# Last mixing block of a hybrid encoder layer: the MLP input's reciprocals taken on token rows, and four smaller reorderings

## The chip, the cores and the metric

The kernel runs on one core of one Trainium2 chip. The metric is the device time of one launch in microseconds (us); three launches were timed. The engines are TensorE (PE in the profile, PEld for its weight loads), VectorE (DVE), ScalarE (ACT), GpSimd (POOL) and SyncE (SP, which here only starts transfers). Each works through its own list of instructions in order, and waits on semaphores that the other engines raise.

## The reference, cut to what matters

One layer over 2048 prompt frames and 32 frames of a running stream, all in float32. The hidden state `h` is the input plus a mixing sub-layer; the MLP follows on its RMS norm.

```python
x_n = rmsnorm(x, norm_mix_g)
q, k, v, u, gate = split(x_n @ w_in)           # 512 | 128 | 128 | 512 | 512 columns
attn = sink_attend(q, k, v, band_mask, sinks)  # chunks of 64, window of 128, a learned sink per head
lru = gelu(gate) * rglru(causal_conv4(u))
h = x + concat(attn, lru) @ w_out
hn = h * rsqrt(mean(h * h, axis=-1) + EPS) * norm_ffn_g
y = rmsnorm(h + square(relu(hn @ w_up)) @ w_down, final_norm_g)
```

The change touches `hn` for the first 696 tokens, that is the mean of squares per token, its root, the reciprocal, and the product with `h` and `norm_ffn_g`; the rest of it moves work without changing what is computed.

## The kernel before, in words

Data lies transposed: channels on the 128 partitions, tokens along the free dimension. Every float32 operand of a large product is split into a high part in the float32r format (made by ScalarE) and a low part, the rest (made by VectorE), and three matmuls are issued in place of one.

**Mixing blocks.** Tokens go in five blocks: the first of 288 (256 prompt frames and the 32 of the stream), then three of 448 in a hardware loop, then a last one of 448 that is written out by itself. In each block TensorE does 14 units of the input projection (u = 0 to 13: four of `u`, four of `gate`, k, v, four of q), 24 matmuls each. Beside them run the convolution, the gates and the recurrence on VectorE, ScalarE and GpSimd. Then come rounds, one per chunk of 64 frames (seven in a block of 448): scores, a bound on the logits (`bound`, VectorE), exponentials (`exps`, ScalarE), the reciprocal of their sum (`share`, VectorE), the product with it (GpSimd), a transpose (`transpose_p`, TensorE), and the product with v (`attend`). Between the rounds stand the 16 halves of the output projection (`out_half`): halves 0 to 7 take the recurrent rows of `w_out`, halves 8 to 15 the attention rows. VectorE adds each half to the residual (`take_out`), which also frees the PSUM bank for the half after next.

**Order of VectorE in a block** (lines 1612 to 1713): for each unit u it takes the result out of PSUM (`take_z`, line 1472), makes the low part of the weights of unit u + 3 (`next_split`, line 1429; from unit 12 on of u + 2), then the recurrence's work for that u. At u = 12 of the first block it sets the sinks (line 1596, eight small instructions); at u = 12 of every block it copies the recurrence's last column (`carry`, line 1665, in the first block one more copy, line 1667); at u = 12 and 13 of the last block it takes two reciprocals of 128x348 (`inverse`, line 1536). The low parts of the recurrent rows (`mix_lo`, line 1672) stand at the end of u = 13 in the first and last block, and at the end of u = 11 and 13 in the loop.

**The hand-over to the next block.** During halves 8 to 15, in four couples, VectorE also makes the next block's input low parts (`low_x`, line 1440; eight chunks c = 0 to 7). In the last couple it does `take_out` of halves 14 and 15, then the low weights of the next block's units 1 and 2, then `low_x` of chunks 5, 6, 7. TensorE's unit 0 of the next block waits chunk by chunk for them. The last `take_out` also starts SyncE's store of the block's second half of `h` (line 803).

**The MLP's input norm before.** In the last block SyncE loads `h` of the first 696 tokens back once all stores have landed (line 778), GpSimd squares and sums it over the eight channel chunks into `sums` (lines 921 to 932), ahead of its own two products for the recurrence (`ix`, line 960). After unit 8 TensorE multiplies `sums` by a matrix of ones (`sum_all2`, lines 2005 and 2006), so that all 128 partitions hold each token's total; ScalarE takes the root of 128x696 (line 1063), VectorE the two reciprocals. Later `normalise0` (line 1544) multiplies the four quarters of `h`, which SyncE has loaded anew (lines 784 and 787), by gain and reciprocal: four instructions of 128x348 each after rounds 3, 4, 5 and 6.

**After the blocks** comes the MLP, 96 units of seven products each in three groups of 696 tokens, which takes two thirds of the time. Neither its order nor its instructions are touched.

A hand-written order rules all of this; there is no planner. What sets the order around the change is each engine's list, quoted here for VectorE at u = 12 and for one round.

```python
if blk.last and u >= 12:
    inverse(0, u - 12)
...
for r in range(rounds):
    share(blk, r)
    if r + 1 < rounds:
        bound(blk, r + 1)
    if r % 2 == 1:
        next_split(blk, Z1 + r // 2)
    take_out(blk, r + 1)
    if r:
        attn_low(blk, r - 1)
    if blk.last and r >= 3:
        normalise0((0, 3, 2, 1)[r - 3])
```

Of the kernel before, what the change touches and what calls it, by code (L numbers as in the profile page):

```python
# [24 lines left out]
F32 = mybir.dt.float32  # L25
# [217 lines left out]
def build_program(nc, x_prompt, x_sample, cache_k, cache_v, state_conv, state_lru, norm_mix_g, w_in, attn_sinks,  # L243
# [4 lines left out]
    with ctx:  # L248
# [166 lines left out]
        share_done = sem("share_done")  # L415
# [9 lines left out]
        sum2_all, std2_done = sem("sum2_all"), sem("std2_done")  # L425
        norm0, hq_sq, hq_sum = sem("norm0"), sem("hq_sq"), sem("hq_sum")
# [131 lines left out]
        def sq_tile():  # L558
            return sq[:, :, :].rearrange("p r n -> p (r n)")[:, 0:TB]

# [440 lines left out]
        def _(act):  # L1001
# [122 lines left out]

            def mix_block(blk):
# [4 lines left out]
                for u in range(Z1):  # L1130
# [4 lines left out]
                    if u == 1 and blk.first:  # L1135
# [4 lines left out]
                          .then_inc(cache_copied, 1)  # L1140
                    if u < LT:
# [23 lines left out]
                    if u == 9 and blk.last:  # L1165
                        deviation2(0)
# [23 lines left out]
                    if u in blk.highs:  # L1190
# [3 lines left out]
                                             ACT.Copy).then_inc(lru_hi, 1)  # L1194
                exps(blk, 0)
# [225 lines left out]
        def _(dve):  # L1421
# [76 lines left out]
            def bound(blk, r):  # L1498
# [3 lines left out]
                sk, minus = (sink_s[m, t, :] if qn == SAMPLE else sink[m, t, :] for t in range(2))  # L1502
                dve.wait_ge(scores_ready, blk.before(7, 5) + r + 1)
# [34 lines left out]
            def normalise0(k):  # L1538

                x, h = hn_slot(k), int(k >= 2)  # L1540
                dve.wait_ge(hn_in[k], 16)
                g = V_GFFN + 4 * (k in (1, 2))
                for c in range(4):
# [46 lines left out]
            def set_sinks():  # L1590

                dve.wait_ge(const_in, 5 * 16)
                for hh in range(2):
                    s8 = sink8[:, :].rearrange("p (a h) -> p a h", h=2)
                    for t, sign in enumerate((1.0, -1.0)):
                        nc.vector.tensor_scalar(sink[hh * HEAD:(hh + 1) * HEAD, t, :], s8[hh * HEAD:(hh + 1) * HEAD, :, hh],
                                                sign, None, ALU.mult)
                        nc.vector.tensor_scalar(sink_s[hh * SAMPLE:(hh + 1) * SAMPLE, t, :],
                                                s8[hh * SAMPLE:(hh + 1) * SAMPLE, :, hh], sign, None, ALU.mult)

            def mix_block(blk):
# [4 lines left out]
                for u in range(Z1):  # L1606
# [5 lines left out]
                    if u == 12 and blk.first:  # L1612
                        set_sinks()
# [56 lines left out]
                    for h in [h for h in range(2) if blk.lows[h] == u]:  # L1670
                        dve.wait_ge(lru_hi, blk.before(2) + h + 1)
                        nc.vector.tensor_tensor(mix_lo[:, 4 + 2 * h:6 + 2 * h, 0:n], tiles(rt, n)[:, 2 * h:2 * h + 2, :],
                                                mix_hi.bitcast(F32)[:, 4 + 2 * h:6 + 2 * h, 0:n], ALU.subtract).then_inc(lru_lo, 1)
# [3 lines left out]
                for r in range(rounds):  # L1677
                    share(blk, r)
                    if r + 1 < rounds:
                        bound(blk, r + 1)  # L1680
                    if r % 2 == 1:
# [4 lines left out]
                    if blk.last and r >= 3:  # L1686
                        normalise0((0, 3, 2, 1)[r - 3])
# [580 lines left out]
```

## Time and profile before

| what | us |
|---|---|
| median of 3 launches | 2032.01 |
| lowest and highest | 2028.29, 2033.16 |
| the profiled execution, its own time | 2031.35 |
| its span, first to last instruction | 2029.5 |
| busy in the span: PE / DVE / ACT / POOL | 1951.0 / 1582.7 / 1087.2 / 423.4 |
| mean granted TensorE clock | 0.988 of full |

The span is 1.85 us shorter than the profiled execution's time, and that time is 0.66 us below the median. In the profile the first block lies at 0 to 137 us, the three loop blocks at 137 to 272, 272 to 407 and 407 to 541, the last block at 541 to 688, the MLP after that. A row of a timeline gives start, duration, engine, line, operation, tiles and shapes, and in brackets how long the engine had been idle before it and what released it. `x4` stands for four instructions merged into one row.

### The profile page before, as it was taken

The page shows a single profiled execution, that of the slowest core. Times are in us where ns is not written, and L with a number is a line of the kernel's source. Part 1 is how long each engine was busy: PE and PEld are TensorE (multiplying, and loading weights), DVE is VectorE, ACT ScalarE, POOL GpSimd, SP SyncE. Part 2 cuts the span into 40 slices and gives each one's busy share as a digit, 9 for nine tenths or more (in the row PEclk, how much of TensorE's full clock was granted, in tenths as well). Part 3 has the DMA queues.
Part 4 walks back from the last instruction along what each step waited for, and adds up shares of the span by engine and source line. Part 5 has one row for each costly group of instructions (what it writes and reads, how often), then busy time and mean ns, then how long its engine had stood idle before and what let it go on. Part 6 is the DMA issues. An engine that isn't in the chain of part 4 may idle for free.

```text
span 2029.5 us, 34143 instructions
## 1 busy us (share of the span) xinstructions
PE 1951.0 (96%) x11697; PEld 1857.0 (92%) x11697; DVE 1582.7 (78%) x2251; ACT 1087.2 (54%) x2063; POOL 423.4 (21%) x370
## 2 busy tenths in 40 slices
PE   6889999999998899999999899999999999999997
PEld 6788888888886799999999899999999899999997
DVE  6869789688798878798888877687778877677776
ACT  6565665765564555555556555444445544444443
POOL 2439557477493001000000101000000100000000
PEclk9999999999998999999999999999999999999999
DMA  6787796876864798678868876567758855555553
GB/s 188 219 235 218 218 282 198 256 239 209 262 203 150 248 294 256 221 226 260 262 221 263 276 224 204 178 191 234 224 181 257 268 175 175 174 178 175 174 176 122
DMA packets 368592, 442.17 MB, mean 218 GB/s; under 512 B 24641, under 2 KB 298593, under 8 KB 368449
## 3 DMA queue, kind: packets, MB, share of 16 engines
q1 hardware_dynamic: 366560, 434.64, 69.3%
q0 software_dynamic: 1888, 5.67, 0.8%
q8 instruction: 83, 1.36, 0.3%
q14 instruction: 61, 0.49, 0.1%
HBM read 346.00 MB, written 94.32 MB: 217 GB/s over the span
## 4 chain that ended last, share of the span: by engine, by line
PE 80%; DVE 10%; ACT 3%; issue 2%; POOL 2%; DMA 2%; SPq 1%; DVEq 0%; ACTq 0%; POOLq 0%
PE results L2163 21%; PE scores_a L2163 15%; PE tail L2163 15%; PE results L1932 12%; PE aux L2163 9%; PE scores_a L1932 4%; DVE hn_lo L1577 1%; DVE w_lo L1429 1%; PE aux L2048 1%; DMA hacc<-h_scratch 1%; DVE xc L1655 1%; PE tail L1983 1%; ACT prob L1103 1%; PE tail L1972 1%; DVE w_lo L1587 1%
## 5 line engine op out<-in xcount | busy, mean ns | idle before, releaser
L1092 ACT ACTIVATE w_hi<-w_raw 128x512 fp32r<-128x512 f32 (+1 forms) x424 | 299.6, 729 | 336.8 <-PE results L2163 160.8
L1587 DVE TENSOR_TENSOR w_lo<-w_raw,w_hi 128x512 fp32r<-128x512 f32 (+1 forms) x424 | 341.7, 824 | 24.9 <-ACT w_hi L1092 24.6
L2163 PE MATMUL results<-hn_hi,w_hi 128*128 128x348 f32 x576 | 187.6, 326 | 6.2 <-ACT held L1336 1.9
L1009 ACT ACTIVATE w_hi<-raw 128x1024 fp32r<-128x1024 f32 x110 | 116.0, 1059 | 133.2 <-PE results L1932 101.3
L2163 PE MATMUL results<-hn_lo,w_hi 128*128 128x348 f32 x576 | 185.7, 322 | 0.0
L2163 PE MATMUL results<-hn_hi,w_lo 128*128 128x348 f32 x576 | 185.6, 322 | 0.0
L1429 DVE TENSOR_TENSOR w_lo<-raw,w_hi 128x1024 fp32r<-128x1024 f32 x110 | 154.2, 1406 | 35.9 <-ACT w_hi L1009 35.8
L2163 PE MATMUL scores_a<-hn_hi,w_hi 128*128 128x348 f32 x480 | 157.2, 328 | 0.1
L2163 PE MATMUL scores_a<-hn_hi,w_lo 128*128 128x348 f32 x480 | 155.9, 325 | 0.0
L2163 PE MATMUL scores_a<-hn_lo,w_hi 128*128 128x348 f32 x480 | 155.7, 324 | 0.0
L985 POOL DMA_DIRECT2D out<-hid_raw x8 | 4.4, 553 | 613.2 <-DVE hid_raw L1762 613.0
L1809 DVE TENSOR_TENSOR hcur<-tail,hcur 128x696 f32<-128x696 f32 x96 | 84.7, 882 | 59.7 <-PE tail L2163 59.4
L1932 PE MATMUL results<-xg_hi,w_hi 128*128 128x448 f32 (+1 forms) x320 | 119.9, 375 | 11.7 <-DVE xg_lo L1440 10.8
L2163 PE MATMUL aux<-hid_hi,w_hi 128*128 128x348 f32 x384 | 124.2, 324 | 2.8 <-issue 2.0
L1932 PE MATMUL results<-mix_hi,w_hi 128*128 128x448 f32 (+1 forms) x320 | 119.7, 374 | 6.5 <-DVE hacc L1531 3.1
L2163 PE MATMUL tail<-hid_hi,w_hi 128*128 128x348 f32 x384 | 123.5, 322 | 1.2 <-DVE hcur L1809 1.2
L2163 PE MATMUL results<-hid_lo,w_hi 128*128 128x348 f32 x384 | 123.7, 322 | 0.0
L2163 PE MATMUL results<-hid_hi,w_hi 128*128 128x348 f32 x384 | 123.6, 322 | 0.0
L2163 PE MATMUL tail<-hid_lo,w_hi 128*128 128x348 f32 x384 | 123.5, 322 | 0.0
L2163 PE MATMUL tail<-hid_hi,w_lo 128*128 128x348 f32 x384 | 123.5, 322 | 0.0
L2163 PE MATMUL aux<-hid_hi,w_lo 128*128 128x348 f32 x384 | 123.5, 322 | 0.0
L2163 PE MATMUL aux<-hid_lo,w_hi 128*128 128x348 f32 x384 | 123.5, 322 | 0.0
(301 smaller groups left out, 5866.5 us busy)
## 6 DMA issues: line engine op xcount, KB each, us to landing
w_raw<-s_raw SPq DMA_DIRECT2D x120, 512.0 KB, 4.0
w_raw<-in_w_up SPq DMA_DIRECT2D x144, 256.0 KB, 4.0
w_raw<-in_w_down SPq DMA_DIRECT2D x144, 256.0 KB, 3.5
w_lo<-s_scratch SPq DMA_DIRECT2D x72, 512.0 KB, 4.3
w_hi<-s_scratch SPq DMA_DIRECT2D x144, 256.0 KB, 3.5
raw<-in_w_in SPq DMA_DIRECT2D x70, 512.0 KB, 5.1
s_raw<-xrow SPq DMA_DIRECT2D x46, 512.0 KB, 5.7
s_scratch<-w_lo SPq DMA_DIRECT2D x36, 512.0 KB, 5.3
```

Of the source, the lines that this page charges most:

```text
L1009: nc.scalar.activation(like_unit1(w_hi[w_slot(n % U1)], n % U1), raw_unit1(n % U1), ACT.Copy).then_inc(w_hi_done, 1)
L1092: nc.scalar.activation(ring(w2_hi, u, ks[0], len(ks)), raw_slots(u, ks[0], len(ks)), ACT.Copy)\
L1103: nc.scalar.activation(prob[m, t, a, 0:nk], scores_of(r, m)[:, a, 0:nk], ACT.Exp, scale=SCALE, bias=soft[m, t, 1, a:a + 1], accum_out=soft ...
L1429: nc.vector.tensor_tensor(like_unit1(w_lo[w_slot(m)], m), raw_unit1(m), like_unit1(w_hi[w_slot(m)].bitcast(F32), m), ALU.subtract).then_in ...
L1577: nc.vector.tensor_tensor(hn_lo[:, k, :, :], hn_source(k), hn_hi.bitcast(F32)[:, k, :, :], ALU.subtract)\
L1587: nc.vector.tensor_tensor(w2_lo[u.s][:, PHYS[ks[0]]:PHYS[ks[0]] + len(ks), :], raw_slots(u, ks[0], len(ks)), ring(w2_hi.bitcast(F32), u, k ...
L1655: ins = nc.vector.tensor_tensor_scan(x, tiles(av, n)[:, j, o:o + m], tiles(ix, n)[:, j, o:o + m], start, ALU.mult, ALU.add)
L1809: nc.vector.tensor_tensor(x, bank2(u, k), x, ALU.add).then_inc(acc_done, 1)
L1932: last = nc.tensor.matmul(out, wt, x(kx), start=(start and i == 0 and part == 0), stop=(stop and i == len(ks) - 1 and part == 2))
L1972: last = nc.tensor.transpose(banks[4][0:nk, a * P:a * P + 2 * qn], prob[0:2 * qn, r % 2, a, 0:nk], ident[0:2 * qn, 0:2 * qn])
L1983: last = nc.tensor.matmul(banks[5][m, 0:4 * qn], vrow[0:nk, r, m], pT[0:nk, r % 2, 2 * kv:2 * kv + 2, 0:2 * qn], start=True, stop=True)
L2163: last = nc.tensor.matmul(out, w, x, start=start and part == 0, stop=stop and part == 2, skip_group_check=True)
```

## The change

- Reciprocals on token rows. After unit 8 of the last block TensorE now makes the six columns `row2(0)`, 116 tokens each, of the sums over channels (`rows_sum2`, six matmuls of one column); ScalarE takes the root of 116x6 (`rows_deviation2`, at u = 9); VectorE takes its reciprocal at the end of u = 10; ScalarE at u = 11 scales six identity blocks by it (`rows_diagonal2`); TensorE spreads them over all partitions with six matmuls of 116 columns in the middle of unit 13 (`rows_spread2`); ScalarE copies the result into `sums` ahead of the first exponentials (`inverse_rows2`). The sum over two 128x348 tiles, the root of 128x696 and the two reciprocals of 128x348 go.
- The 16 instructions of `normalise0` are spread over rounds 2 to 6 as 2, 1, 3, 1, 3, ahead of the round's split, and the last six stand after the split that follows the rounds. Its order of quarters stays 0, 3, 2, 1.
- At the hand-over the low parts of chunks 5, 6, 7 stand between `take_out` of halves 14 and 15, ahead of the two splits.
- The sinks are set by ScalarE at u = 1 of the first block, with a semaphore that VectorE waits for once.
- The copies of `carry` stand at u = 13, behind `mix_lo`.
- In the loop blocks the first transposes of the next block's input are cut in two, one half before and one half after the last `transpose_p`.

```diff
+            def rows_deviation2():
+                act.wait_ge(rows2, 1)
+                nc.scalar.activation(row2(0), aux[0:YR, 0, 0:YT], ACT.Sqrt, scale=1.0 / D, bias=eps_t[0:YR, 0:1]).then_inc(row2_std, 1)
+            def rows_diagonal2():
+                act.wait_ge(row2_inv, 1)
+                for r in range(YT):
+                    nc.scalar.activation(diag2(r), ident[0:YR, 0:YR], ACT.Copy, scale=row2(1)[:, r:r + 1]).then_inc(diag2_done, 1)
+            def inverse_rows2():
+                act.wait_ge(sum2_all, 1)
+                nc.scalar.activation(sums[:, :, :], tail[:, :, 0:NH], ACT.Copy).then_inc(std2_done, 1)
...
                     if u == 9 and blk.last:
-                        deviation2(0)
+                        rows_deviation2()
+                    if u == 11 and blk.last:
+                        rows_diagonal2()
...
+                if blk.last:
+                    inverse_rows2()
                 exps(blk, 0)
...
-                    if u == 12 and blk.first:
-                        set_sinks()
...
-                    if blk.last and u >= 12:
-                        inverse(0, u - 12)
-                    if u == 12:
+                    if blk.last and u == 10:
+                        dve.wait_ge(row2_std, 1)
+                        nc.vector.reciprocal(row2(1), row2(0)).then_inc(row2_inv, 1)
+                    for h in [h for h in range(2) if blk.lows[h] == u]:
+                        dve.wait_ge(lru_hi, blk.before(2) + h + 1)
+                        nc.vector.tensor_tensor(mix_lo[:, 4 + 2 * h:6 + 2 * h, 0:n], tiles(rt, n)[:, 2 * h:2 * h + 2, :],
...
+                    if u == 13:
                         link(nc.vector.tensor_copy(carry[:, :].rearrange("p (j o) -> p j o", o=1), tiles(xc, n)[:, :, end - 1:end]))
...
                     if r + 1 < rounds:
                         bound(blk, r + 1)
+                    if blk.last and r >= 2:
+                        normalise0(range((0, 2, 3, 6, 7)[r - 2], (2, 3, 6, 7, 10)[r - 2]))
...
-                    if blk.last and r >= 3:
-                        normalise0((0, 3, 2, 1)[r - 3])
...
                 next_split(blk, Z1 + 3)
+                if blk.last:
+                    normalise0(range(10, 16))
                 for couple in range(4):
                     take_out(blk, 8 + 2 * couple)
+                    if nxt and couple == 3:
+                        low_x(nxt, range(5, KT))
                     take_out(blk, 9 + 2 * couple)
...
-                    if nxt and couple >= 1:
+                    if nxt and 1 <= couple < 3:
                         low_x(nxt, range(max(0, 3 * couple - 4), 3 * couple - 1))
...
+            def rows_spread2():
+                pe.wait_ge(diag2_done, YT)
+                for r in range(YT):
+                    h, c = divmod(r, YT // 2)
+                    last = nc.tensor.matmul(tail[:, h, c * YR:(c + 1) * YR], ones[0:YR, :], diag2(r), start=True, stop=True)
+                last.then_inc(sum2_all, 1)
...
                             if cs[0] == 0 and u == 11:
                                 value_windows(blk)
+                            if cs[0] == 0 and u == 13 and blk.last:
+                                rows_spread2()
...
                     if nxt and not blk.first and r == len(blk.rounds) - 1:
-                        transpose_x(nxt, 0)
+                        transpose_x(nxt, 0, (0,))
                     transpose_p(blk, r)
+                    if nxt and not blk.first and r == len(blk.rounds) - 1:
+                        transpose_x(nxt, 0, (1,))
```

## Rows read from the trace of the kernel before

**Rows 1.** Busy time by stage: third loop block, last block from 590; stretch, length, engines, clock.
```profile
407.00:541.20 134.20, 131.67 (x701) 113.61 (x701) 107.83 (x138) 82.22 (x164) 85.38 (x75) 1.00 0.78 237
...
590.00:688.20 98.20, 83.72 (x437) 70.56 (x435) 83.25 (x118) 46.81 (x108) 37.32 (x29) 0.93 0.58 178
```

**Rows 2.** Timeline of VectorE in the first block, u = 12 and 13.
```profile
82.77 0.15 DVE L1596 TENSOR_SCALAR sink<-sink 64x4 f32<-64x4 f32 x1
...
84.41 0.61 DVE L1665 COPY carry<-xc 128x4 f32<-128x4 f32 x1
...
85.26 0.52 DVE L1472 TENSOR_TENSOR qT<-results,rstd 128x256 f32<-128x256 f32 x2
```

**Rows 3.** Timeline of TensorE at the hand-over of the second to the third loop block.
```profile
406.00 0.47 PE L1932 MATMUL results<-xg_hi,w_hi 128*128 128x448 f32 x1 [1.20 <-DVE xg_lo L1440]
```

**Rows 4.** Timeline of TensorE in the last round of the third loop block.
```profile
511.74 0.60 PE L1972 MATMUL tail<-ident,prob 128*128 128x128 f32 x4
513.03 0.65 PE L1983 MATMUL tail<-pT,vrow 128*64 128x256 f32 x4 [0.69 <-ACT pT L1110]
```

**Rows 5.** Chain that ended last, from the last loop block into the last block: start, us, what.
```profile
536.61 4.53 DMA h_scratch<-hacc
...
587.10 2.48 POOL ix L960
```

**Rows 6.** Timeline of VectorE in the last block, u = 6 to round 3.
```profile
589.67 1.53 DVE L1633 SCALAR_TENSOR_TENSOR xc<-rt,av 128x896 f32<-128x896 f32 x1 [2.09 <-POOL ix L960]
...
614.05 1.45 DVE L1661 TENSOR_TENSOR rt<-gT,xc 128x896 f32<-128x896 f32 x1
...
618.64 2.32 DVE L1536 RECIPROCAL sums<-sums 128x348 f32<-128x348 f32 x1
...
624.16 2.09 DVE L1672 TENSOR_TENSOR mix_lo<-rt,mix_hi 128x896 fp32r<-128x896 f32 x2
...
630.26 0.62 DVE L1531 TENSOR_TENSOR hacc<-results,xT 128x448 f32<-128x448 f32 x1 [1.87 <-PE results L1932]
...
646.75 2.05 DVE L1544 SCALAR_TENSOR_TENSOR hn_raw<-hn_raw,vec,sums 128x348 f32<-128x348 f32 x4
```

**Rows 7.** Timeline of TensorE in the last block: end of unit 13, half 0, rounds 5 and 6, half 8.
```profile
615.80 0.37 PE L1932 MATMUL results<-xg_hi,w_lo 128*128 128x448 f32 x1
...
625.40 0.71 PE L1932 MATMUL results<-mix_hi,w_hi 128*128 128x448 f32 x1 [2.22 <-DVE mix_lo L1672]
...
656.21 0.33 PE L1972 MATMUL tail<-ident,prob 128*128 128x128 f32 x1 [1.41 <-POOL prob L971]
...
662.15 0.33 PE L1972 MATMUL tail<-ident,prob 128*128 128x128 f32 x1 [2.30 <-POOL prob L971]
...
665.18 0.71 PE L1932 MATMUL results<-mix_hi,w_hi 128*128 128x448 f32 x1 [0.82 <-DVE mix_lo L1519]
```

**Rows 8.** Busy time by stretch, with the granted clock, while half 0 of the last block runs.
```profile
628.00:630.00 2.00, 2.00 (x6) 1.76 (x6) 0.38 (x1) 0.89 (x7) 0.00 (x0) 0.50 0.38 12
```

**Rows 9.** Timeline of VectorE at the hand-overs of the second and the third loop block.
```profile
401.97 2.91 DVE L1429 TENSOR_TENSOR w_lo<-raw,w_hi 128x1024 fp32r<-128x1024 f32 x2 [0.47 <-ACT w_hi L1009]
404.80 3.28 DVE L1440 SCALAR_TENSOR_TENSOR xg_lo<-xT,vec,xg_hi 128x448 fp32r<-128x448 f32 x3
...
533.42 1.85 DVE L1440 SCALAR_TENSOR_TENSOR xg_lo<-xT,vec,xg_hi 128x448 fp32r<-128x448 f32 x3
```

**Rows 10.** Timeline of ScalarE: the row norm's diagonals of a loop block, and u = 13 of the last.
```profile
398.80 1.21 ACT L1057 ACTIVATE diag<-ident,rowstat 112x112 f32<-112x112 f32 x4
...
616.39 1.04 ACT L1009 ACTIVATE w_hi<-raw 128x1024 fp32r<-128x1024 f32 x1
```

**Rows 11.** Timeline of TensorE: spreading the row norm of a block with four diagonals.
```profile
535.62 1.04 PE L2015 MATMUL aux<-diag,ones 112*128 112x112 f32 x8
```

**Rows 12.** Instructions on the tile `hn_raw`: issue of two quarters, and landing of all three.
```profile
L784 SPq DMA_DIRECT2D hn_raw<-h_scratch x2: 427/1087/1747, 633.6 to 634.7; - x2
...
DMA to landing us min/median/max: 4.2/7.6/10.2
```

More of the change, by code:

```diff
@@ L559, in sq_tile, with row2, diag2 @@
             return sq[:, :, :].rearrange("p r n -> p (r n)")[:, 0:TB]
+        def row2(j):
+            return tiny[0:YR, 2 * j:2 * j + 2, :].rearrange("p a b -> p (a b)")[:, 0:YT]
+        def diag2(r):
+            return sq[:, :, :].rearrange("p r n -> p (r n)")[0:YR, r * YR:(r + 1) * YR]
         def sums_flat():
@@ L1123, in deviation1, with set_sinks @@
                 nc.scalar.activation(rstd[:, 0:blk.n], aux[:, 0, 0:blk.n], ACT.Copy).then_inc(std_done, 1)
+            def set_sinks():
+                act.wait_ge(const_in, 5 * 16)
+                s8 = sink8[:, :].rearrange("p (a h) -> p a h", h=2)
+                for dst, rows in ((sink, HEAD), (sink_s, SAMPLE)):
+                    for hh in range(2):
+                        m = slice(hh * rows, (hh + 1) * rows)
+                        for t, sign in enumerate((1.0, -1.0)):
+                            last = nc.scalar.activation(dst[m, t, :], s8[m, :, hh], ACT.Copy, scale=sign)
+                last.then_inc(sink_set, 1)
             def mix_block(blk):
@@ L1140, in mix_block @@
                           .then_inc(cache_copied, 1)
+                        set_sinks()
                     if u < LT:
@@ L1502, in bound @@
                 sk, minus = (sink_s[m, t, :] if qn == SAMPLE else sink[m, t, :] for t in range(2))
+                if blk.first and r == 0:
+                    dve.wait_ge(sink_set, 1)
                 dve.wait_ge(scores_ready, blk.before(7, 5) + r + 1)
@@ L1536, in inverse, with normalise0 @@
                 link(nc.vector.reciprocal(sums[:, h, at], sums[:, h, at]))
[L1538 to L1543, printed above, removed]
+            def normalise0(at):
+                dve.wait_ge(std2_done, 1)
+                for i in at:
+                    k, c = (0, 3, 2, 1)[i // 4], i % 4
+                    x, h = hn_slot(k), int(k >= 2)
+                    g = V_GFFN + 4 * (k in (1, 2))
+                    dve.wait_ge(hn_in[k], 16)
                     nc.vector.scalar_tensor_tensor(x[:, c, :], x[:, c, :], vec[:, g + c:g + c + 1], sums[:, h, :],
@@ L1588, in weights_low @@
                                             ring(w2_hi.bitcast(F32), u, ks[0], len(ks)), ALU.subtract).then_inc(wlo_done, len(ks))
[L1590 to L1599, printed above, removed]
             def mix_block(blk):
@@ L1661, in mix_block @@
                         nc.vector.tensor_tensor(pair(rt, n, h), pair(gT, n, h), pair(xc, n, h), ALU.mult).then_inc(mixed, 1)
-                    if blk.last and u >= 12:
-                        inverse(0, u - 12)
-                    if u == 12:
+                    if blk.last and u == 10:
[4 more added lines that the diff above has]
+                        nc.vector.tensor_tensor(mix_lo[:, 4 + 2 * h:6 + 2 * h, 0:n], tiles(rt, n)[:, 2 * h:2 * h + 2, :],
+                                                mix_hi.bitcast(F32)[:, 4 + 2 * h:6 + 2 * h, 0:n], ALU.subtract).then_inc(lru_lo, 1)
+                    if u == 13:
                         link(nc.vector.tensor_copy(carry[:, :].rearrange("p (j o) -> p j o", o=1), tiles(xc, n)[:, :, end - 1:end]))
@@ L1669, in mix_block @@
                             nc.vector.tensor_copy(state[:, 24:28], carry[:, :]).then_inc(state_set, 1)
[L1670 to L1673, printed above, removed]
                 bound(blk, 0)
@@ L1934, in product, with transpose_x @@
                 return last
-            def transpose_x(blk, r):
+            def transpose_x(blk, r, halves=range(2)):
                 if blk.first and r == 0:
@@ L1941, in transpose_x @@
                 pe.wait_ge(x_in[r], 16 * (in_first if blk.first else blk.before(1, in_first) + 1))
-                for half in range(2):
+                for half in halves:
                     if r:
@@ L1968, in transpose_p @@
                 pe.wait_ge(probs_done, blk.before(7, 5) + r + 1)
+                if blk.last and r == 0:
+                    pe.wait_ge(std2_done, 1)
                 if r:
@@ L2001, in out_half, with rows_sum2 @@
                 last.then_inc(ready, 1)
+            def rows_sum2():
+                for r in range(YT):
+                    last = nc.tensor.matmul(aux[0:YR, 0, r:r + 1], sums_flat()[:, r * YR:(r + 1) * YR], ones[:, 0:1],
+                                            start=True, stop=True)
+                last.then_inc(rows2, 1)
+            def rows_spread2():
+                pe.wait_ge(diag2_done, YT)
+                for r in range(YT):
+                    h, c = divmod(r, YT // 2)
+                    last = nc.tensor.matmul(tail[:, h, c * YR:(c + 1) * YR], ones[0:YR, :], diag2(r), start=True, stop=True)
+                last.then_inc(sum2_all, 1)
             def sum_all2(b):
```

7 lines of the change are left out of this document (4 added, 3 removed).

## The prediction

> **What bounds the kernel now.** I read the busy time by stage first, since shares over the whole span hide the stages. A loop block has TensorE busy for 131.67 of 134.20 us [rows 1]: there only TensorE's few gaps can be won. The last block has room from 590 us on (83.72 of 98.2, clock 0.93), and so has the first. The MLP is not touched and should move as one piece. The timelines of the stages then give what ends each wait. First block: VectorE goes through sinks, carry copies and `take_z` without a pause [rows 2] while TensorE waits for the last q. Hand-over: TensorE starts unit 0 and stands 1.20 us for the low part of chunk 5 [rows 3], then twice briefly, some 0.2 us, for chunks 6 and 7. Last round of a loop block: 0.69 us for the copy of the transposed probabilities [rows 4]. Last block: the chain of waits runs store, reload, GpSimd's sums, and GpSimd's second `ix` [rows 5], for which VectorE waits 2.09 us; from 589.67 VectorE is without a gap through two reciprocals until `mix_lo` [rows 6]; TensorE, done with unit 13 at 616.17, can begin half 0 only at 625.40 [rows 7], and runs it at half the clock, 1.2 GHz [rows 8].
>
> **Sinks and carry, first block.** VectorE loses 84.41 - 82.77 = 1.64 us of sinks and 85.26 - 84.41 = 0.85 us of copies ahead of `take_z` [rows 2]; the copies come back behind `mix_lo`. TensorE's wait shortens by 2.49, the softmax chain by 1.64. Ends: -1.4 (the semaphore and the copies cost more than seen) and -2.6 (TensorE's half-clock stretch shrinks too). I take -2.1, between the two, since the rounds start with the later of both. ScalarE's eight small instructions fall into a wait of 5 us for VectorE there; without that cover they'd cost at most what VectorE paid, 1.6. In the loop, two copies fewer ahead of the last q and one more behind `mix_lo` lie in a wait for TensorE: nothing, or 0.1 per block.
>
> **Hand-over.** The three low parts go ahead of the two splits, so unit 0 finds its chunks. Gain 1.20 + 2 x 0.2 = 1.6 at the second and third loop block [rows 3], next to nothing at the first: -3.2 in all. What is late next: the splits of units 1 and 2 and `take_out` of half 15, by the three low parts, 1.85 us when alone and 3.28 beside GpSimd [rows 9]. The split of unit 1, in the middle of 2.91 us from 401.97, was done at 403.4; it moves to 405.8 to 406.7, and TensorE wants it at 404.8 - 3.3 + 4.9 = 406.4. So the cover is thin: ends -3.2 and 0.
>
> **Transposes in two halves.** The last `transpose_p` ends half of the eight transposes (0.98 us for all) earlier, and the other half stands in the 0.69 us wait [rows 4]: -0.45 per loop block, three times: -1.4 (ends -1.5 and -0.6, if ScalarE's two copies of the transposes now stand ahead of the attention's high part).
>
> **Hand-over to the last block.** Here the same move costs. SyncE's store at 536.61 starts the chain of [rows 5], and waits for the last `take_out`, which now stands behind three low parts: 1.85 at the rate of [rows 9] while GpSimd rests, up to 3.28 beside it; some 2.4. Store, reload and GpSimd's list behind them keep their lengths, so the second `ix` ends later and with it VectorE's step at 589.67. TensorE's 1.6 us from chunks 5 to 7 is lost in that wait. Beside a waiting VectorE, GpSimd's own steps get shorter, so I take +1.9 (ends +1.2 and +2.7). From here on I keep the clock of the rows and add these shifts at the end.
>
> **Last block, rows in place of reciprocals.** VectorE loses 2 x 2.32 us [rows 6] and gains one small reciprocal of some 0.2, which ends at 614.05 + 1.45 + 0.2 = 615.7. ScalarE stands at u = 11 in front of it, with split 14, the value copies and both `mix_hi` queued behind. Its six diagonals take 6/4 x 1.21 = 1.8 us [rows 10]: 617.5. TensorE stands in the middle of unit 13 from about 616.17 - 2.45 = 613.7 to 617.5, a hole of 3.8 us; six spreading matmuls at 1.04 / 4 each [rows 11] take 1.6, the second half of the unit 2.45: 621.5. After holes of 2.4 to 3.6 us the clock fell to 1.2 GHz [rows 8], so I add 1.8 (ends 0 and 4): unit 13 ends at 623.3. Then ScalarE's split and `mix_hi` follow (1.04 [rows 10] and about as much), and VectorE's second `mix_lo` (1.05) ends at 626.5, against 624.16 + 2.09 = 626.25 [rows 6]. So the long reciprocals have been traded for TensorE's hole. What is won: half 0 starts before that, at the full clock, so `take_out` 0 waits no more until 630.26 but for its own split, 628.9: -1.3, and TensorE some -1.5.
> The copy into `sums` (under 1 us) lies in ScalarE's wait for the bound.
>
> The Trainium skill's page "ScalarE: Activation LUTs", in its rules for kernel authors, budgets about 0.3 us per instruction plus 0.83 ns per element: an estimate of 2.4 us for six diagonals of 116 columns, where the row gives 1.8; by the page the total below would be 0.6 us smaller. The row is of the same operation, so it decides.
>
> **Last block, rounds.** Before, four steps of `normalise0` (2.05 us, [rows 6]) in rounds 3 to 5 made the last two rounds' transposes late by 1.41 and 2.30; such a round took 662.15 - 656.21 = 5.94 us [rows 7], so one with a single step takes about 5.94 - 3 x 0.51 = 4.4, and one with three, without a split of 1.2, no more. But two now stand in round 2, at about 639.1, in front of a `take_out` and a low part: the first quarter, issued at 633.6, landed some 7.6 us later [rows 12], 641.2, and its issue waits for split 15, 0.5 us later now. VectorE stands 2.6 us there. From 641.7 it needs 3.6 us more (two steps, `take_out`, low part, `share`, GpSimd's product) to the transposes of round 3, 645.3, and three rounds of 4.4 to 4.5 bring the last ones to 658.7 instead of 662.15. The third quarter, issued two rounds later (4.2 us to land, [rows 12]), holds VectorE to some 659.2 before the last `take_out` and low parts, so half 8 starts at 663.1 instead of 665.18 [rows 7]. The last six steps (3.1 us) stand in VectorE's wait for half 8. Sum: -2.1. Ends: -3.8 (no wait for the quarters) and 0 (the clock stays low longer, or the quarters land at the 10.2 of [rows 12]).
>
> **Sum.** -2.1 - 3.2 - 1.4 + 1.9 - 2.1 = -6.9 us. The profiled execution takes 2031.35 (span 2029.5), 0.66 below the median; its sum is 2024.45, and against the median of 2032.01 it is 2025.1. A measurement of this kernel can tell about 0.3%, 6.1 us, from no change; -6.9 lies just beyond. All the good ends together give -9.9, all the bad ones +0.7; since they won't all fall together I let this case reach from -9.9 to -3, 2022.1 to 2029.0.
>
> **The rivals.**
> *More: the hole is filled.* If the diagonals come in time, or the clock holds through the hole, and the quarters have landed, half 8 starts 4.5 us sooner and the chain of GpSimd loses only 1.2: -2.1 - 3.2 - 1.4 + 1.2 - 4.5 = -10, 2022.0. Against it stands that the hole's two ends are both in VectorE's and TensorE's fixed order.
> *The last block gives nothing.* The hole and the wait for the quarter take all that the reciprocals leave, the store costs 2.7: -2.1 - 3.2 - 1.4 + 2.7 = -4.0, 2028.0. For it: 0.2 us of difference in `mix_lo` above.
> *The hand-over does not do what it says.* The wait moves from unit 0 to unit 1, whose split comes later than 406.4: -6.9 + 3.2 = -3.7, 2028.3. For it: GpSimd's 3.28 us [rows 9].
> *Slower: the clock.* The hole in unit 13, longer than those after which the clock had fallen, leaves TensorE at 1.2 GHz through rounds 0 to 2, as VectorE's waits cut its work. Half 0 took 630.26 - 625.40 = 4.86 us at that clock [rows 6, 7], 2.4 more than at the full one; with a round's small matmuls that is some 3.3 per round, three times 9.9, in place of a gain: 2032.0 - 6.9 + 9.9 = 2035.0. It decides if the clock is still 0.50 when the transposes of round 2 run. Against it: in the rows half 0 alone brought the clock back, with more waiting around it.
>
> **How the numbers follow.** Forecast 0.52, the filled hole 0.12, nothing from the last block 0.18, the hand-over 0.12, the clock 0.06. The forecast's spread of some 2 us to both sides puts two thirds of its chance, 0.35, beyond 6.1 us; with the filled hole that makes faster 0.47. Same holds the rest of the forecast, 0.17, and the two smaller gains: 0.47. Slower: 0.06. The range 2021.5 to 2030.5 takes in these four cases, half a us more below and 1.5 us of further bad ends above, and leaves the clock's case out.
>
> **What would show it.** TensorE without the waits at unit 0 of the loop blocks, and none new at unit 1; a wait of 3 to 4 us in unit 13 of the last block, released by ScalarE's diagonals; VectorE waiting about 2.5 us for `hn_raw` in round 2; the store into the last block some 2 us behind half 15's end; the last transposes of the last block without a wait over 1 us. The MLP's length the same. The prediction is wrong if unit 13 shows no hole, if the loop blocks keep their length, or if the MLP's length changes.

## The result, and the profile after

| | before | after |
|---|---|---|
| median of 4 launches, us | 2031.91 | 2020.63 |
| lowest and highest | 2028.29, 2033.16 | 2019.45, 2022.26 |
| the profiled execution, its span | 2031.35, 2029.5 | 2022.26, 2020.4 |

The ratio is 0.9948, 95% interval 0.9931 to 0.9965: 11.3 us less by the medians, where 6.9 less was forecast; 2020.6 lies 0.9 us below the range. The two profiled executions differ by 9.1 us: the one of after is the slowest of its four.

**The loop.** Busy time by stretch of the kernel after, two periods of the loop, each from the last `attend` of one block to that of the next (columns as in [rows 1]):

```profile
238.10:370.34 132.24, 131.71 (x704) 114.13 (x704) 107.43 (x138) 82.15 (x165) 87.92 (x76) 1.00 0.81 243
370.34:502.58 132.24, 131.72 (x704) 114.15 (x704) 108.26 (x138) 82.05 (x165) 86.90 (x76) 1.00 0.80 242
```

The same stretches of the kernel before:

```profile
243.16:378.08 134.92, 132.45 (x703) 114.01 (x703) 109.07 (x137) 82.21 (x165) 87.35 (x75) 1.00 0.79 239
378.08:513.03 134.95, 132.47 (x703) 114.01 (x704) 108.58 (x138) 82.22 (x165) 86.78 (x76) 1.00 0.78 235
```

So a block is 2.70 us shorter; the forecast had 1.6 + 0.45 = 2.05. The timeline of VectorE at the second hand-over, which answers to [rows 9], shows the new order, the three low parts between the two take-outs and the two splits behind:

```profile
392.49 0.62 DVE L1572 TENSOR_TENSOR hacc<-results,hacc 128x448 f32<-128x448 f32 x1
393.02 2.84 DVE L1479 SCALAR_TENSOR_TENSOR xg_lo<-xT,vec,xg_hi 128x448 fp32r<-128x448 f32 x3
395.79 0.61 DVE L1572 TENSOR_TENSOR hacc<-results,hacc 128x448 f32<-128x448 f32 x1
396.32 2.90 DVE L1468 TENSOR_TENSOR w_lo<-raw,w_hi 128x1024 fp32r<-128x1024 f32 x2
```

TensorE starts unit 0 at 393.74, has no wait in it (against [rows 3]) and none at unit 1. In the last round, 0.30 us of the 0.69 of [rows 4] are left:

```profile
502.58 0.65 PE L2020 MATMUL tail<-pT,vrow 128*64 128x256 f32 x4 [0.30 <-ACT pT L1133]
```

**The last block.** Timeline of GpSimd and VectorE at the products for the recurrence, of ScalarE and TensorE in unit 13, of VectorE in rounds 2 and 6, and of TensorE at the second low part, half 8 and the MLP's start (they answer to [rows 5 to 7]):

```profile
538.24 1.35 POOL L933 TENSOR_TENSOR sums<-hacc 128x696 f32<-128x696 f32 x1 [2.60 <-DMA hacc<-h_scratch]
...
572.88 1.53 DVE L1663 SCALAR_TENSOR_TENSOR xc<-rt,av 128x896 f32<-128x896 f32 x1 [5.17 <-POOL ix L967]
580.91 1.54 DVE L1663 SCALAR_TENSOR_TENSOR xc<-rt,av 128x896 f32<-128x896 f32 x1 [2.08 <-POOL ix L967]
...
607.36 1.80 ACT L1076 ACTIVATE sq<-ident,tiny 116x116 f32<-116x116 f32 x6 [14.60 <-DVE tiny L1694]
609.22 2.91 PE L2052 MATMUL tail<-sq,ones 116*128 116x116 f32 x12 [3.72 <-ACT sq L1076]
...
617.85 0.44 PE L1967 MATMUL results<-mix_hi,w_hi 128*128 128x448 f32 x1 [0.38 <-DVE mix_lo L1697]
618.01 1.09 DVE L1697 TENSOR_TENSOR mix_lo<-rt,mix_hi 128x896 fp32r<-128x896 f32 x1 [0.31 <-ACT mix_hi L1230]
634.64 1.73 DVE L1587 SCALAR_TENSOR_TENSOR hn_raw<-hn_raw,vec,sums 128x348 f32<-128x348 f32 x2 [3.54 <-DMA hn_raw<-h_scratch]
652.31 1.07 DVE L1587 SCALAR_TENSOR_TENSOR hn_raw<-hn_raw,vec,sums 128x348 f32<-128x348 f32 x2 [1.52 <-DMA hn_raw<-h_scratch]
656.07 0.61 PE L1967 MATMUL results<-mix_hi,w_hi 128*128 128x448 f32 x1 [0.81 <-DVE mix_lo L1560]
679.35 0.43 PE L2219 MATMUL results<-hn_hi,w_hi 128*128 128x348 f32 x1 [0.72 <-DVE hacc L1572]
```

The hole is there, 3.72 us, released by ScalarE's diagonals; the clock behind it is 0.50 from 610 to 614. Half 8 starts 9.1 us sooner than before, the MLP 8.85 (688.20 before), the span ends 9.1 sooner. Of these, 5.1 are won ahead of the first loop block's last `attend` (238.10 against 243.16), in part by chance: at 40 us the clock fell in the kernel before and not in this execution (last section).

### The profile page after: what moved, and what is told of

Same layout as the page of the kernel before. It is cut to its first block, busy times and chain, and to the rows that moved or that the text cites. A ratio compares the mean times of both kernels' runs of the same rounds, so it can differ in the third digit from the quotient of the medians.

```text
span 2020.4 us, 34198 instructions
## 1 busy us (share of the span) xinstructions
PE 1948.2 (96%) x11717; PEld 1856.5 (92%) x11717; DVE 1570.8 (78%) x2242; ACT 1089.5 (54%) x2078; POOL 424.7 (21%) x370
## 4 chain that ended last, share of the span: by engine, by line
PE 82%; DVE 8%; ACT 3%; DMA 3%; issue 2%; POOL 2%; SPq 1%; DVEq 0%; ACTq 0%; POOLq 0%
PE results L2219 21%; PE scores_a L2219 15%; PE tail L2219 15%; PE results L1967 13%; PE aux L2219 9%; PE scores_a L1967 4%; DVE hn_lo L1620 1%; PE aux L2100 1%; DVE w_lo L1468 1%; DMA hacc<-h_scratch 1%; PE tail L2020 1%; DMA hn_raw<-h_scratch 1%; PE tail L2009 1%; ACT w_hi L1016 1%; PE aux L1983 1%
## 5 line engine op out<-in xcount | busy, mean ns | idle before, releaser
L1630 DVE TENSOR_TENSOR w_lo<-w_raw,w_hi 128x512 fp32r<-128x512 f32 (+1 forms) x424 | 341.9, 824 | 23.8 <-ACT w_hi L1115 23.6
```

What stands on the lines that cost most here:

```text
L1630: nc.vector.tensor_tensor(w2_lo[u.s][:, PHYS[ks[0]]:PHYS[ks[0]] + len(ks), :], raw_slots(u, ks[0], len(ks)), ring(w2_hi.bitcast(F32), u, k ...
```

## The experiments

All ratios are to the kernel before, run beside them, with their 95% interval. The traces are compared by three stretches: to the last `attend` of the first loop block, the two periods after it, and from the third such `attend` to the MLP's first matmul ("last block"). One profiled execution of each carries some 2 us of noise, the clock's among it; the MLP behind the three stretches, which no run touches, took 1338.2 to 1342.2 us in the 17 profiles.

| kernel | median us | ratio (interval) | to the first `attend` | periods | last block |
|---|---|---|---|---|---|
| before, profiled | | | 243.16 | 134.92, 134.95 | 175.17 |
| after, first and again | 2020.63, 2020.90 | 0.9948, 0.9943 (0.9930, 0.9956) | 238.10, 240.46 | 132.24, 132.24; 132.42, 132.15 | 176.77, 174.47 |
| e1_sinks | 2030.20 | 0.9998 (0.9989, 1.0006) | 238.93 | 134.67, 135.41 | 175.18 |
| e2_low | 2025.71 | 0.9970 (0.9959, 0.9981) | 240.62 | 132.82, 132.54 | 179.12 |
| e3_halves | 2030.57 | 1.0000 (0.9991, 1.0008) | 240.13 | 134.56, 136.31 | 177.06 |
| e4_rows | 2028.78 | 0.9991 (0.9983, 1.0000) | 240.64 | 135.51, 135.34 | 175.60 |
| l1_norows | 2022.45 | 0.9955 (0.9942, 0.9969) | 237.57 | 132.31, 132.15 | 176.77 |
| l2_nolow | 2026.83 | 0.9973 (0.9964, 0.9983) | 241.25 | 136.35, 136.45 | 175.24 |
| l3_nosinks | 2021.95 | 0.9954 (0.9940, 0.9967) | 239.89 | 132.15, 132.15 | 173.80 |
| f1_ix | 2018.07 | 0.9938 (0.9926, 0.9950) | 238.03 | 132.86, 132.18 | 173.55 |
| f2_spread | 2017.44 | 0.9924 (0.9911, 0.9936) | 239.34 | 132.16, 132.34 | 173.31 |
| f12_both | 2017.41 | 0.9917 (0.9904, 0.9931) | 238.29 | 132.15, 132.23 | 171.17 |
| f4_norm | 2017.42 | 0.9923 (0.9910, 0.9937) | 239.02 | 132.14, 132.32 | 171.85 |
| f6_store | 2019.19 | 0.9935 (0.9921, 0.9948) | 238.49 | 132.38, 132.35 | 173.60 |
| f3_all | 2011.54 | 0.9905 (0.9890, 0.9920) | 238.14 | 133.15, 132.44 | 165.23 |
| f5_best | 2010.72 | 0.9896 (0.9880, 0.9912) | 239.42 | 132.41, 132.16 | 164.08 |

### One part alone

Each is the kernel before with the lines of the change that the diff above shows for that part. Sinks and carry copies:

```diff
-                    if u == 12 and blk.first:
-                        set_sinks()
```


> The kernel before with the first block's part alone: sinks on ScalarE, carry copies behind the low parts. Theory 'order': VectorE's last take-out of q comes 2.5 us sooner and the first block ends 2.0 to 2.5 us sooner, -2.2 us in all; the other 1.9 us that the changed kernel won between 40 and 67 us was TensorE's clock, which fell to 1.2 GHz after the 2.6 us wait at 40.6 in one execution and not in the other, so it may or may not show here, whatever the change. Rival 'ScalarE': the 1.9 us belong to the sinks' move, so this kernel has them too, always: -4.2 us, with the full clock at 40 to 47 us.

TensorE's second wait for q fell from 3.35 to 0.84 us, as both theories had it; the time did not move beyond its interval (1.2 us more to 2.2 less), at whose edge the theory's 2.2 lies. The 1.9 us belong to the clock: here it fell at 40 us too, so the rival is out.

The hand-over:

```diff
+                    if nxt and couple == 3:
+                        low_x(nxt, range(5, KT))
...
-                    if nxt and couple >= 1:
+                    if nxt and 1 <= couple < 3:
```


> The kernel before with the hand-over alone: low parts of chunks 5 to 7 ahead of the splits. Theory 'restart': three waits at unit 0 cost TensorE not their 1.6 us of idle time but 2.3 to 2.5, since each lets the pipeline run empty; the period of a loop block falls by 2.3 us, twice, 0.5 more at the first hand-over; the last hand-over gives 1.7 us back through the later store and GpSimd, so -3.5 us. Rival 'idle time': 1.6 us per period, -3.2 and +1.9, that is -1.3 us.

The ratio says 6.1 us less (3.9 to 8.3), far from the rival's 1.3 and more than the theory's 3.5. The six periods of before, e1 and e4 have a mean of 135.1; here they are 132.82 and 132.54, 2.45 less. The last block is the longest of all, 179.12: GpSimd's first sum starts 38.05 us behind the third `attend` (544.03 - 505.98), against 34.08 before. Of these 4.0 us the later start of the store is 2.6 (26.2 behind that `attend`, 23.6 before), and 1.3 are a store that took 5.83 us to land where before's took 4.53.

The transposes in halves, then the last block's part (reciprocals and normalising steps, the diff above):

```diff
-                        transpose_x(nxt, 0)
+                        transpose_x(nxt, 0, (0,))
                     transpose_p(blk, r)
+                    if nxt and not blk.first and r == len(blk.rounds) - 1:
+                        transpose_x(nxt, 0, (1,))
```


> The kernel before with the transposes in two halves alone. Theory: the last round's wait falls from 0.69 to 0.30 us, -0.4 us per loop block, -1.2 us. Rival (the prediction's term): -1.4 us; if ScalarE's two copies of the transposes stood in front of the attention's high part, -0.6 us. The trace's period decides, not the time.

The wait is 0.30 in all three blocks, 0.39 less; the time shows nothing, and the second period is 136.31, for a reason that the next section shows.

> The kernel before with the last block's part alone: reciprocals on token rows and the spread normalising steps. Theory: the hole in unit 13 and the half clock behind it eat what the reciprocals leave, and the wait of about 3.5 us for the quarter of h in round 2 what the spread leaves: half 8 within 0.7 us of before (-0.4). Rival (the prediction): -2.1 us. Rival 'late GpSimd': in the changed kernel the last block was spoilt only by the later store; here, with the store at its old place, half 8 comes 2 to 4 us sooner.

1.8 us less (0 to 3.5): nearer to the prediction's size than to the theory's, but the interval holds both. From the hole's start at 614.11 half 8 (663.80) is 49.7 us away, where the forecast had 49.4 (663.1 - 613.7) and the kernel before has 51.5 (665.18 - 613.7). That the whole stretch is no shorter in the trace (175.60) fits a fall of the clock behind the third hand-over, worth 1.8 us (next section).

### The whole, and one part left out

> The changed kernel again, unaltered, timed as often as the single parts. Theory 'sum of parts': the four parts alone gave -0.2, -4.7, +0.1 and -1.7 us, so it stands 6 to 7 us below the kernel before. Rival 'more than the parts': with the waits at the hand-over gone, TensorE's clock is spared as well, and it stands 9 to 11 us below, as in the first comparison. The traces also tell whether the stretch of 1.2 GHz at 40 to 47 us comes and goes by itself.

0.9943 is 11.6 us (8.9 to 14.2), above the 6 to 7 of the theory; by the ratios the parts alone sum to 8.3. So each part was undone in the whole, by the same lines turned back (here the hand-over):

```diff
-                    if nxt and couple == 3:
-                        low_x(nxt, range(5, KT))
...
-                    if nxt and 1 <= couple < 3:
+                    if nxt and couple >= 1:
```


> The changed kernel without the last block's part (long reciprocals and four normalising steps in rounds 3 to 6 as before). Theory 'noise': the last block's part is worth 0 to 2 us here as alone, so 1 us above the changed kernel, about 9.5 below the kernel before. Rival 'they help each other': beside the later store the reciprocals on rows are worth 4 us or more, since VectorE comes late to them: 6 to 7 us below the kernel before.

> The changed kernel without the hand-over's part. Theory 'undersized term': the period of a loop block is 2.3 to 2.5 us longer again, twice, 0.5 more at the first hand-over, less the 1.7 to 3 us of the earlier store: 3 to 4.7 us above the changed kernel. Rival 'they help each other': 6 us or more above it, with TensorE's clock at 1.2 GHz behind one or more of the hand-overs.

> The changed kernel without the first block's part (sinks on VectorE, carry copies at u = 12). Theory: the first block ends 1.2 to 2.5 us later and all behind it moves as one piece, so 1.2 to 2.5 us above the changed kernel, though alone the part gave only 0.2 (interval some 1.7 to both sides). Rival: what the first block gains is lost at the next wait anyway, as alone: within 0.5 us of the changed kernel.

Against 0.9943 the last block's part is worth 2.4 us, the hand-over 6.1, the sinks 2.2, each within its interval of what it gave alone (1.8, 6.1, 0.4). Whether the sinks are worth 0.4 or 2.2 stays open. The hand-over is the large one either way. 6.1 is what the rival of l2_nolow had, but as e2_low alone gave 6.1 too, it is not that the parts help each other. The trace without the part shows what the waits cost; it is of the slowest of eleven executions (2030.81, the fastest took 2022.70), so it probably shows the clock near its worst. Timeline of TensorE at the second hand-over of l2_nolow, then its busy time by stretch there and behind the two other hand-overs:

```profile
403.94 0.37 PE L1965 MATMUL results<-xg_hi,w_lo 128*128 128x448 f32 x1
405.98 0.47 PE L1965 MATMUL results<-xg_hi,w_hi 128*128 128x448 f32 x1 [1.67 <-DVE xg_lo L1479]
406.28 0.37 PE L1965 MATMUL results<-xg_lo,w_hi 128*128 128x448 f32 x1
406.49 0.36 PE L1965 MATMUL results<-xg_hi,w_lo 128*128 128x448 f32 x1
407.05 0.47 PE L1965 MATMUL results<-xg_hi,w_hi 128*128 128x448 f32 x1 [0.20 <-DVE xg_lo L1479]
...
408.12 0.74 PE L1965 MATMUL results<-xg_hi,w_hi 128*128 128x448 f32 x1
```

```profile
270.00:274.00 4.00, 3.80 (x11) 2.72 (x10) 2.17 (x3) 0.78 (x1) 3.52 (x4) 0.61 1.05 326
406.00:410.00 4.00, 3.80 (x11) 2.71 (x12) 2.42 (x3) 0.26 (x1) 3.23 (x4) 0.68 1.11 341
542.00:546.00 4.00, 3.61 (x11) 2.67 (x12) 2.35 (x3) 0.38 (x1) 3.77 (x5) 0.75 1.07 340
```

Two things cost more than the idle time. First, matmuls that follow each other start 0.21 us apart (406.28 to 406.49), so without the wait the next one had started at 403.94 + 0.21 = 404.15: it lost 1.83, not 1.67, and its successor comes 0.30 behind it, not 0.21. Each wait costs 0.25 us more than the bracket says, the short ones too (0.56 us from 406.49 to 407.05, where 0.21 would do, and 0.30 again behind it). The Trainium skill's page "Perfetto Trace Analysis" (Tensor Engine Instruction) has it that the start shown is the start of the prefetch and the end a computed one; the trace agrees, with durations of 0.36 at a distance of 0.21. Second, the clock falls to 1.2 GHz behind all three hand-overs here. In the five profiles with the old hand-over it did so behind 6 of 15 (two in e3_halves, one in e4_rows, three here, none in before and e1_sinks); in the twelve with the new one, behind none of 36. A period with it takes 136.31 to 136.45, without it 134.56 (both with halved transposes): 1.8 us each time.

### What the last block waits for

GpSimd's products ahead of its last two sums (`product` is its step on `ix`, taken from its old place); the spreading behind the first scores; both; no normalising step in round 2:

```diff
                 for c in range(KT):
+                    if c >= KT - 2:
+                        product(c - KT + 2)
...
-                            if cs[0] == 0 and u == 13 and blk.last:
-                                rows_spread2()
...
                 scores(blk, 0, (0,))
+                if blk.last:
+                    rows_spread2()
...
-                    if blk.last and r >= 2:
-                        normalise0(range((0, 2, 3, 6, 7)[r - 2], (2, 3, 6, 7, 10)[r - 2]))
+                    if blk.last and r >= 3:
+                        normalise0(range((0, 1, 4, 5)[r - 3], (1, 4, 5, 8)[r - 3]))
```


> The changed kernel with GpSimd's two products for the recurrence moved ahead of the last two of the eight sums. Theory 'GpSimd's list': the last block is late because VectorE waits 5.17 and 2.08 us for these products, behind sums that nobody needs before unit 8 is done; without those waits TensorE's waits of 0.42, 2.91 and perhaps 1.22 us in units 4 to 12 go, and the last block gets 3 to 5 us shorter; the hole in unit 13 stays between 2 and 4 us. Rival 'TensorE's hole decides': the work ahead is hidden by the hole anyway, which grows by what is won: within 1 us of the changed kernel.

> The changed kernel with the six spreading matmuls behind the first scores instead of in the middle of unit 13. Theory 'hole': unit 13 runs through and ends 8 us sooner in the trace (the hole of 3.7, the spread, the half clock), and half 0 starts 2 to 4 us sooner, since VectorE's take-out of q and the second low part come sooner; half 8 then comes 1 to 3 us sooner, less the longer wait for the quarter of h, which is loaded when its bank and buffer are free. Rival 'the wait moves': TensorE waits for VectorE's q instead, as before the change (3.6 us), and the time stays within 1 us.

> The changed kernel with GpSimd's products ahead of the last two sums and the spreading behind the first scores, and nothing else. Alone the two gave 2.8 and 3.5 us. Theory 'one chain': the first makes VectorE's reciprocal and so ScalarE's diagonals earlier, the second makes TensorE independent of them; together they give 5 to 7 us, and VectorE's wait for the quarter of h in round 2 grows to 4 us or more. Rival 'same time twice': both only shorten the wait in unit 13, so together they give no more than the larger, 3.5 us.

> The changed kernel with no normalising step in round 2 (1, 3, 1, 3 in rounds 3 to 6, eight behind the rounds). Theory 'quarter': VectorE's wait of 3.5 us in round 2 goes, the wait of 1.5 us for the third quarter in round 6 too, and half 8 comes 2 to 4 us sooner; the eight steps behind the rounds make TensorE wait about 1 us at half 10. Rival: the wait in round 2 lies beside ScalarE's and TensorE's own work (its two waits there sum to 1.7 us), so no more than 1.5 us.

After's last block has a mean of 175.6 in two traces. In the traces the four take 2.1, 2.3, 4.4 and 3.8 us from it, so there the two moves add. The times don't settle it: the four gain 1.0, 3.9, 5.3 and 4.1 by the ratios and 2.8, 3.5, 3.5 and 3.5 by the medians, each uncertain by some 3.5 us, and by the medians both together give no more than the larger, as the rival had it. f1 fell short of its 3 to 5 us in the trace as VectorE's wait for GpSimd's next products, 2.71 in after, grew to 4.34: they stand behind sums of weights that wait for a transfer. f12 has the same 4.34, and its wait for the quarter stayed at 3.53, where 4 or more were expected. Timeline of VectorE and GpSimd in f1_ix:

```profile
589.76 1.06 POOL L949 TENSOR_TENSOR xrow<-xrow 128x256 f32<-128x256 f32 x1 [4.60 <-DMA xrow<-in_w_down]
...
596.36 4.03 DVE L1692 TENSOR_TENSOR_SCAN xc<-av,carry,ix 128x448 f32<-128x448 f32 x2 [4.34 <-POOL ix L979]
```

f3_all moves these too, and has all of the above:

```diff
-            "last": {"start": (-2, -1), "ix0": (0,), "ix1": (1, 2), "scan": (3, 4), 2: (5,)}}
+            "last": {"start": (-2, -1), "ix0": (0,), "ix1": (1,), "scan": (2, 3, 4), 2: (5,)}}
```


> The changed kernel with both moves, GpSimd's second pair of products also one step ahead of the sums of the MLP's weights, and no normalising step in round 2 (1, 3, 1, 3 in rounds 3 to 6, eight behind the rounds). Theory: VectorE's waits of 5.2, 2.1 and 2.7 us for GpSimd, TensorE's hole of 3.7 and VectorE's wait of 3.5 for the quarter of h are all on one chain, so the gains add: 5 to 8 us below the changed kernel. Rival: after the first of them TensorE's own work bounds the last block, 83 us of work in its 98, and the rounds cost what they cost: 2 to 4 us.

Its last block is 10.4 us shorter than after's, where f12's 4.4 and f4's 3.8 make 8.2, so in the traces none of the three waits (for GpSimd, the hole, the quarter) hides another. Its time is 7.7 us shorter (by the medians 9.4). In unit 13 TensorE runs through, and the clock stays at 2.4 GHz to the MLP. Timeline of TensorE in f3_all, then busy time by stretch of the last block of after and of f5_best:

```profile
605.59 0.36 PE L1974 MATMUL results<-xg_hi,w_lo 128*128 128x448 f32 x1
605.88 0.49 PE L2003 MATMUL scores_a<-kT,qT 64*128 64x128 f32 x4
606.30 1.59 PE L2059 MATMUL tail<-sq,ones 116*128 116x116 f32 x12
607.83 0.49 PE L2003 MATMUL aux<-kT,qT 64*128 64x128 f32 x4
```

```profile
602.58:679.35 76.77, 66.26 (x341) 54.05 (x342) 57.95 (x102) 41.63 (x108) 19.63 (x18) 0.91 0.56 168
```

```profile
603.99:668.07 64.08, 57.05 (x325) 45.91 (x324) 55.20 (x96) 40.53 (x106) 19.92 (x19) 1.00 0.69 205
```

Two finer moves, the first alone as f6_store, both in f5_best:

```diff
-                        low_x(nxt, range(5, KT))
+                        low_x(nxt, range(5, KT - 1))
                     take_out(blk, 9 + 2 * couple)
+                    if nxt and couple == 3:
+                        low_x(nxt, range(KT - 1, KT))
...
-                    normalise0(range(8, 16))
+                    normalise0(range(8, 12))
...
+                        if couple == 0:
+                            normalise0(range(12, 16))
```


> The changed kernel with the low part of chunk 7 behind the take-out of half 15 and chunks 5 and 6 ahead of it, so that the store into the last block starts sooner. Theory (the prediction's step, told backwards): the take-out fills VectorE's wait for half 15 and ends about 0.9 us sooner, the store with it, and GpSimd's first sum; the second product and VectorE's step behind it come 0.9 us sooner; no wait comes back at unit 0, whose chunk 7 is needed some 3 us later. Rival: the store waits for something else (its queue), and GpSimd's first sum stands where it did.

> The kernel with both moves and no normalising step in round 2, which took 2011.5 us, with two more: the low part of chunk 7 stands behind the take-out of half 15, and the last four normalising steps behind the second couple's start. Theory: the wait of 1.16 us at half 10 goes; the store starts about 0.9 us sooner, but GpSimd's products no longer wait for its chain: -1 us, so about 2010.5. Rival: the four steps make the later parts of the MLP's input late, and the MLP starts where it did.

In f6 VectorE's second step stands 77.13 us behind the third `attend` (580.35 - 503.22), in after 78.33 and 1.2 us later, and the store starts 1.1 us sooner (25.1 against 26.2): the store follows the take-out, and the rival is out. How much of it VectorE has back is not shown, since l3_nosinks, with the store as in after, stands at 77.39. f5_best is the fastest, 22 us below before by the medians and 10 below after. Of its own two moves little can be told: the wait of 1.16 at half 10 went, one of 1.72 came at half 12.

## Why the prediction was right in direction and short in size

- **Sinks, -2.1.** Measured 0.4 alone, less than either end of the forecast, and 2.2 in the whole, between them; the forecast lies within both intervals.
- **Hand-over, -3.2 with ends -3.2 and 0: the step that failed.** "Gain 1.20 + 2 x 0.2 = 1.6" priced three waits by their idle time and took that for the most that could be won. They cost 2.45 per period, and 1.8 more where the clock fell behind them, which the profile of before did not happen to show. Twice 2.45, about 0.5 at the first hand-over (one wait of 0.19, estimated with 0.25 on top), and 3 x 6/15 x 1.8 = 2.2 for the clock (an estimate: the third one falls into the last block) make 7.6; less the forecast's 1.9 for the last block 5.7, and 6.1 was measured both ways. The forecast had -3.2 + 1.9 = -1.3. The missing 4.8 us (2.6 to 7.0 by the interval of e2_low) cover the whole error of 4.4 to 4.7, and for the same reason the range ended too high. The clock's 2.2 is the weakest term: the mean granted clock over whole executions (0.9893 in the seven of e2_low, 0.9890 in the 31 of before beside them; 0.9909 in the eleven of l2_nolow, 0.9914 in after_again) would give it 0.5 to 1.0 us, each give or take 1. With that the sum is 4.0 to 4.5, still within the interval; how the 6.1 divide beyond the periods stays open.
- That unit 1's split would come in time held: TensorE has no wait at unit 1. The rival that moves the wait there is out. (The earlier end, 405.8, should have been 405.3 by the forecast's own 403.4 + 1.85; nothing hangs on it.)
- **Transposes, -1.4.** 0.39 per block in the traces, 1.2 in all; too small for the time to show.
- **Hand-over to the last block, +1.9.** VectorE's step behind the second product stands 78.33 us behind the third `attend`, 76.64 before: +1.7, as forecast, but by one pair of executions. The other four profiles with the old hand-over have 77.33 to 78.58 (in three of them the clock had fallen behind it), and the seven with the new one and GpSimd's list and the low parts as in after 77.39 to 79.89. That the store starts 2.2 to 2.6 us later holds in all of them; how much of it reaches VectorE stays open.
- **Last block, -2.1.** 1.8 alone, 2.4 in the whole; from the hole's start to half 8 the trace of after has 50.6 us (656.07 - 605.50), e4_rows 49.7, the forecast 49.4. The hole was forecast at 3.8 and is 3.72; the clock behind it cost 2.7 rather than 1.8 (spread and half a unit took 6.8 us, 4.1 at the full clock), and VectorE waited 3.54 for the quarter, not 2.6 (it took 8.53 us to land, not 7.6), and 1.52 more for the third quarter in round 6, which the forecast named without a size. What the normalising steps in more rounds give back must have been larger than forecast in turn; that is what is left over, and no run measures it alone.
- **The MLP** took 1341.05 us to the end of the span, 1341.30 before: the same.
- The rival of the filled hole had nearly the right time, 2022.0, for a wrong reason: the hole was not filled. f12_both, where TensorE runs through unit 13, takes 4.4 us more out of the last block in its trace.

## What to carry to other kernels

Price a wait of TensorE by the distance of the matmuls' starts on both sides of it, not by the idle time in brackets (which is 0.25 us too short per wait here), and let the good end of the range lie beyond the idle time: a wait can bring the clock down behind it (6 of 15 here) even if the one profile at hand doesn't show that. Where a stage hangs on an engine that is hardly busy, look through that engine's list for work that nobody needs yet: two reorderings of GpSimd's list, one of TensorE's and one of VectorE's took 9.4 us by the medians (7.7 by the ratios), beside the 10.8 (11.6) of the whole change.

## What the runs showed of the hardware

**The clock differs from execution to execution at the same place.** Behind the wait of 2.6 us at 40 us, where all the kernels but for the sinks run the same work, it fell in 13 of 17 profiles; of the two of after, the same kernel, it fell in the second and not in the first. Busy time by stretch of the kernel before, then of e2_low, which has the same instructions up to there:

```profile
40.00:44.00 4.00, 3.37 (x10) 2.83 (x11) 3.29 (x9) 3.98 (x8) 0.49 (x1) 0.50 0.94 297
```

```profile
40.00:44.00 4.00, 4.00 (x29) 3.82 (x28) 3.33 (x6) 3.97 (x8) 1.70 (x2) 1.00 1.07 365
```

**Even a small copy on VectorE can wait for GpSimd.** Timeline of VectorE in after, the copy of 128x12 while GpSimd stands idle (560.67 to 563.25), then of VectorE and GpSimd in f1_ix, the same copy:

```profile
562.95 0.17 DVE L1655 COPY uT<-uT 128x12 f32<-128x12 f32 x1
```

```profile
567.17 2.12 POOL L968 TENSOR_TENSOR ix<-ix,xc 128x896 f32<-128x896 f32 x1
567.28 2.04 DVE L1662 COPY uT<-uT 128x12 f32<-128x12 f32 x1
```

The copy that takes 0.17 us ends at 569.32, with GpSimd's product (569.29). The Trainium skill's page "SBUF — State Buffer" (Who interferes with whom) says that VectorE shares its second pair of ports with GpSimd, that a VectorE instruction in a mode with two ports, which copies can enter, contends for it, that the first to issue holds it for its whole instruction, and that the other is blocked. The trace agrees for this copy: GpSimd's product started 0.11 us ahead of it.
